# A mixers' input written as one stage, turns moved inside two projections, shared first chunks, a small load moved ahead

**Profiler page.** One profiled execution on the slowest core, in us unless ns is written; L12 is line 12 of the kernel. 1 busy time (PEld: TensorE's weight loads), 2 busy tenths in 40 slices (PEclk: granted clock), 3 DMA queues, 4 the chain that ended last, 5 costly groups with the idle time before them and its releaser, 6 DMA issues. The chain is left out here.

```text
span 3234.3 us, 31668 instructions
## 1 busy us (share of the span) xinstructions
PE 2534.7 (78%) x10713; PEld 1787.0 (55%) x10713; DVE 1902.9 (59%) x3749; ACT 868.0 (27%) x2183; POOL 1321.5 (41%) x977
## 2 busy tenths in 40 slices
PE   6998988987898879788799789996201336999995
PEld 4667887775666777777567654442100335444442
DVE  5664343433311872520356489999988999555555
ACT  3532333212121551311232223333100337111111
POOL 0003233342322114221000247777877884555554
PEclk9998998998899889889765899998655557999998
DMA  3221000221223003121000289999999996999998
GB/s 120 78 66 40 14 14 28 79 79 54 65 91 104 1 1 98 60 77 54 1 4 1 87 298 379 374 370 357 339 376 356 328 326 204 387 388 398 399 401 332
DMA packets 215626, 584.39 MB, mean 181 GB/s; under 512 B 21944, under 2 KB 75608, under 8 KB 215344
## 3 DMA queue, kind: packets, MB, share of 16 engines
q0 software_dynamic: 110592, 402.70, 33.5%
q1 hardware_dynamic: 104880, 179.76, 16.1%
HBM read 580.22 MB, written 2.18 MB: 180 GB/s over the span
## 5 line engine op out<-in xcount | busy, mean ns | idle before, releaser
L2615 POOL DMA_INDIRECT expert_weights<-in_peer_u,expert_ids x384 | 465.3, 1212 | 156.8 <-issue 112.2
L2672 DVE CUSTOM_DVE_ANT_0 expert_weights<-expert_weights,xn 128x1024 f32<-128x1024 f32 x384 | 458.7, 1225 | 55.0 <-DMA expert_weights<-in_peer_u,expert_ids 51.3
L2864 PE MATMUL ex_lone<-expert_weights,ex_diag 128*128 128x512 f32 x512 | 242.3, 629 | 45.7 <-ACT ex_diag L2769 45.7
L2893 PE MATMUL qu_qp<-weights_raw,expert_weights 128*128 128x512 f32 x512 | 245.0, 601 | 9.6 <-DMA weights_raw<-in_peer_v 8.2
L2893 PE MATMUL qu_sp<-weights_raw,expert_weights 128*128 128x512 f32 x512 | 240.6, 592 | 0.0
L2864 PEld LDWEIGHTS ex_lone<-expert_weights,ex_diag 128*128 128x128 f32 x512 | 101.8, 203 | 176.0 <-issue 172.2
L2758 ACT ACTIVATE ex_small<-expert_dots 128x1 f32<-128x1 f32 x256 | 51.2, 200 | 544.4 <-DVE expert_dots L2672 537.0
L2893 PEld LDWEIGHTS qu_qp<-weights_raw,expert_weights 128*128 128x128 f32 x512 | 92.9, 189 | 145.1 <-issue 80.2
L2615 POOL DMA_INDIRECT expert_weights<-in_peer_v,expert_ids x128 | 141.0, 1101 | 62.3 <-issue 33.9
L2893 PEld LDWEIGHTS qu_sp<-weights_raw,expert_weights 128*128 128x128 f32 x512 | 97.3, 190 | 122.5 <-issue 122.5
L2877 PE MATMUL ex_build<-consts,expert_keys 128*128 128x128 f32 x4 | 1.4, 447 | 195.3 <-DVE expert_gates L2684 195.3
(11 more groups left out here) (548 smaller groups left out, 6584.8 us busy)
## 6 DMA issues: line engine op xcount, KB each, us to landing
weights_raw<-in_peer_v SPq DMA_DIRECT2D x128, 512.0 KB, 6.6
weights_raw<-in_a_w_in SPq DMA_DIRECT2D x24, 1024.0 KB, 5.4
weights_raw<-in_b_w_in SPq DMA_DIRECT2D x16, 1024.0 KB, 5.2
weights_raw<-in_peer_query SPq DMA_DIRECT2D x16, 1024.0 KB, 6.7
weights_raw<-in_w_in SPq DMA_DIRECT2D x14, 1024.0 KB, 5.2
weights_raw<-in_a_w_out SPq DMA_DIRECT2D x8, 1024.0 KB, 5.0
weights_raw<-in_b_w_out SPq DMA_DIRECT2D x8, 1024.0 KB, 5.1
expert_weights<-in_peer_u,expert_ids POOLq DMA_INDIRECT x384, 6.2
```

The source lines that it names most:

```text
L2615: nc.gpsimd.indirect_dma_start(out=row, out_offset=None, in_=table, in_offset=bass.IndirectOffsetOnAxis(ap=ids[:, tile, s:s + 1], axis=0)) ...
L2672: nc.vector.tensor_tensor_reduce(u, u, xn[:, tile, :], 1.0, 0.0, ALU.mult, ALU.add, dot[:, tile % 2, s:s + 1]).then_inc(dotted, 1)
L2864: last = nc.tensor.matmul(acc[FIRST][half][:, :], diag[:, s % DIAGS, :], v_row(FIRST, s)[:, half * 512:(half + 1) * 512], start=False, sto ...
L2893: last = nc.tensor.matmul(acc[tile][half][:, :], w_t[:, k, b, :], v_block(b)[:, half * 512:(half + 1) * 512], start=False, stop=b == BLOCK ...
```

**Starting point.**

| | us |
|---|---|
| median of three runs | 3235.53 |
| lowest and highest | 3227.89, 3237.36 |
| the profiled execution, its time | 3236.09 |
| its span in the trace | 3234.3 |

**Computes.**

```python
# first_block
x = x + gated_deltanet_mixer(rms_norm(x), a_w_in, a_conv, ..., a_w_out)      # "delta"
x = x + swa_sink_mixer(rms_norm(x), b_w_in, ..., b_sinks, b_w_out, k, v)     # "window"
# second_block, 16 meta tokens put in front: 528 rows
z = rms_norm(h) @ w_in                        # 3600 columns
mq, mk, mv, mo, mi, mf, fq, fk, fv, ff = split(z)
qk = silu(causal_conv4(concat(mq, mk)))
y_m = mlstm(qk, mv, mo, mi + b_i, mf + b_f)   # gates: running sums and maxima of mi, log_sigmoid(mf)
y_f = forgetting_attention(fq, fk, fv, ff)    # logits + c[t] - c[s], c = cumsum(log_sigmoid(ff))
h = h + concat(y_m, y_f) @ w_out
h = h + peer(rms_norm(h), ...)                # 16384 experts, 128 chosen per token
```

**Change tried.** Six edits, in the order of the program:

1. `stage_delta_in` writes the gate rows to `scratch` itself, three chunks before its end; the write and the wait at the head of `stage_delta_chunks` go.
2. `split_first` is new: ACT rounds the first piece of an unsplit input, which `split_whole` did on DVE. `stage_delta_out` and `stage_proj_n` with `whole` now have a shared opening, with 1024 of 2048 columns for ACT and POOL. In "do" POOL's power stands behind its first split, and the DVE step that it needs stands behind `split_whole`.
3. In "wa" the sinks' load stands ahead of the three tables.
4. `stage_turn` is gone. `stage_proj_turned` turns four tiles at a time inside the projection; ACT rounds straight out of PSUM, DVE subtracts out of PSUM. It serves "ob" and "o2". PSUM banks of the products: 4 instead of 8.
5. The five stages of the mixers' input become one, `stage_mixer_in` ("mi"), over 14 chunks. The split's second part is made by DVE for every chunk but the first's 512 columns, in place of POOL. The gates' products stand behind the third tile, their chain of steps between the tiles, their transposes behind the thirteenth. Temporary rows lie in `y` and `so`.
6. `negc` is filled by DMA: one row of DRAM for each head, read by all partitions, issued at the head of `stage_mlstm`.

```diff
@@ Split
-    def split_lo(self, pool):
-        ...
+    def split_opening(self, pool):
+        pool.wait_ge(self.opened_hi, 1)
+        self.lower(0, slice(0, self.POOL))
+    def split_rest(self, pool):
+        pool.wait_ge(self.hi_ready, 1)
+        self.lower(1)
...
@@ stage_delta_in, SP
                 core.ring.order(sp, split.w, c, c % 2)
+                if c == chunks - 3:
+                    sp.wait_ge(vdone, 9)
+                    sp.wait_ge(adone, 2)
+                    sp.dma_start(bass.AP(scratch.tensor, 0, [[2 * T, HA], [T, 2], [1, T]]), rows[:, :, :]).then_inc(rows_out, 16)
@@ stage_delta_chunks, SP
-            sp.dma_start(bass.AP(scratch.tensor, 0, [[2 * T, HA], [T, 2], [1, T]]), rows[:, :, :]).then_inc(rows_out, 16)
-            sp.wait_ge(rows_out, 16)
             for h in range(HA):
@@
+def split_first(nc, whole, parts, first):
+    nc.scalar.activation(parts[0][:, 0:4, :], whole[:, 0:4, :], ACT.Copy).then_inc(first, 1)
@@ stage_delta_out
-        split = Split(nc, core, ctx, "do")
+        split = Split(nc, core, ctx, "do", True, 1024)
...
         def _(pool):
+            split.split_opening(pool)
             pool.wait_ge(meaned, 1)
             nc.gpsimd.tensor_tensor(rstd[:, 1, :], ...ALU.pow).then_inc(rooted, 1)
-            split.split_lo(pool)
+            split.split_rest(pool)
...
         def _(act):
-            for b in range(2):
-                split.split_hi(act, 0, b)
+            split.open_scalar(act)
+            split_first(nc, whole, h_t, h_first)
+            split.split_hi(act, 0, 1)
@@ stage_window_attention, SP
+            sp.dma_start(snk[:, :], sinks.partition_broadcast(P)).then_inc(loaded, 16)
             for n in range(3):
                 table.load(sp, scratch, biases[1][:, 8 * n:8 * n + 8, :], 8 + 8 * n, bias_landed[1 + n])
-            sp.dma_start(snk[:, :], sinks.partition_broadcast(P)).then_inc(loaded, 16)
@@
+def stage_proj_turned(nc, core, tag, src, emit):
+    ...
+        def _(pe):
+            turn(0)
+            split.wait_opened(pe)
+            for c in range(w.chunks):
+                if c < w.parts:
+                    pe.wait_ge(h_split, 4 * c + 4)
+                    if c + 1 < w.parts:
+                        turn(c + 1)
+                products_n(nc, pe, w, split, h_t, X_COLS, ps, c, free, product, spent)
+    ...
+        def _(dve):
+            split.open_vector(dve)
+            for k in range(n):
+                dve.wait_ge(h_hi, k + 1)
+                nc.vector.tensor_tensor(h_t[1][:, k, :], tp[k % 4][:, :], h_t[0][:, k, :].bitcast(F32), ALU.subtract).then_inc(h_split, 1)
@@
+def stage_mixer_in(nc, core, h_t, w_in, taps, mqk, fqk, vm, vf, so, y, mrow, acol, emcol, scratch):
+    ...
+        def _(sp):
+            for c in range(2, N):
+                ...
+                core.ring.order(sp, chunks[c][0], chunks[c][1], c % 2)
+                if c == column_chunks:
+                    sp.wait_ge(vstep, 7)
+                    sp.dma_start(bass.AP(scratch.tensor, 0, [[T2, HF], [1, T2]]), nc8).then_inc(rows_out, 16)
+    ...
+        def _(pe):
+            for n in range(NT):
+                project(n)
+                if n == 2:
+                    gate_products()
+                if n == 12:
+                    turn_gates()
+            for c in range(column_chunks, N):
+                multiply(c)
+    ...
+        def _(dve):
+            nc.vector.memset(wg, 0.0).then_inc(g_zeroed, 1)
+            ...
+            for n in range(NT):
+                if n < NC:
+                    convolve(n)
+                if n % 2:
+                    split_lo(n // 2 + 2)
+                if n == 0:
+                    dve.wait_ge(g_loaded, 48)
+                    split_small(nc, dve, wg, wp, g_split)
+                if n == 4:
+                    gate_slopes()
+                if n == 8:
+                    gate_sums()
@@ stage_mlstm, SP
+            sp.dma_start(negc[:, :, :], bass.AP(scratch.tensor, 0, [[0, P], [T2, HF], [1, T2]])).then_inc(rows_landed, 16)
```

More of the change, by code:

```diff
@@ L1210, in split_hi @@
         def split_hi(eng):
-            for c in range(0 if whole is not None else 1 if beside is None else 2, w.chunks):
+            for c in range(1 if beside is None else 2, w.chunks):
                 if c >= 2:
@@ L1217, in _ @@
         def _(act):
[L1218 to L1219 removed]
+            split.open_scalar(act)
+            if whole is not None:
+                split_first(nc, whole, h_t, h_first)
             if beside is not None:
@@ L1828, in _ @@
+            for n in range(2):
+                sp.wait_ge(split_ready, N - 2 + n)
+                core.ring.order(sp, after, n, n)
+            sp.wait_ge(rows_out, 16)
+        @block.gpsimd
+        def _(pool):
+            pool.wait_ge(opened_hi, 1)
+            nc.gpsimd.tensor_tensor(split.lo[0][:, 0:opening], core.ring.raw[0][:, 0:opening], split.hi[0][:, 0:opening].bitcast(F32),
+                                    ALU.subtract).then_inc(opened_rest, 1)
         @block.tensor
         def _(pe):
-            pe.wait_ge(split, 2)
@@ new lines, in multiply @@
+            def multiply(c):
+                g, part = group_of(c)
+                hi, lo = halves(c)
+                for i, (rows, col) in enumerate(groups[g]):
+                    u = first_unit[g] + i
+                    if part == 0 and u >= 6:
+                        pe.wait_ge(taken, u - 5)
+                    elif part == 0 and u >= 2:
+                        pe.wait_ge(kept, 2 * NT - 5 + u)
+                    for k in range(4):
+                        kk = 4 * part + k
+                        last = matmul_parts(nc, unit_ps[u % 6][0:rows, :], (h_t[0][:, kk, col:col + rows], h_t[1][:, kk, col:col + rows]),
+                                            (hi[:, k, :], lo[:, k, :]), kk == 0, kk == KD - 1)
+                    if part:
+                        last.then_inc(whole, 1)
+                if part == 0:
+                    last.then_inc(spent, 1)
@@ L1865, in _ @@
+            for c in range(column_chunks, N):
+                g, part = group_of(c)
+                if part:
+                    for i, (rows, col) in enumerate(groups[g]):
+                        act.wait_ge(whole, first_unit[g] + i + 1)
+                        emit(g, i, rows, unit_ps[(first_unit[g] + i) % 6][0:rows, :]).then_inc(taken, 1)
+                if c + 2 < N:
+                    split_hi(c + 2)
         @block.vector
         def _(dve):
-            nc.vector.memset(wg[:, :, :], 0.0).then_inc(zeroed, 1)
```

462 lines of the change are left out of this document (253 added, 209 removed).

**Predicted.** PE bounds the projection stages, with time lost at seams between them; 61 + 1 + 8.5 + 8.5 + 1.4 + 3.4 + 8.7 + 1.8 = 94.3 us off 3236.1 gives 3141.8, predicted 3142, range 3106 to 3168.

**After the run.** New time over old: 0.9704, so faster.

| | before | after |
|---|---|---|
| median | 3233.85 us (4 runs, 3227.89 to 3237.36) | 3136.23 us (4 runs, 3126.26 to 3146.60) |
| profiled execution, its span | 3236.09, 3234.3 | 3137.72, 3135.9 |
| mean granted TensorE clock | 0.856 | 0.863 |

The ratio is 0.9704, with a 95% interval of 0.9676 to 0.9731: 97.6 us less by the medians, where 94 were forecast. One more run of before came to the first three, which is why its median moved.

What follows compares the result with a forecast made beforehand.

Steps and rivals of the forecast that it cites:

- Mixers' input: First product of "pm" to first matmul of "ml": one dense row of products, 242.8 to 181.7 us, 61 us less.
- Rival 2: In "mi": PE starved at twelve chunk boundaries because DVE makes the split late, 24 to 36 us back, 3166 to 3178; 11%.
- rival 3: In "mi": TensorE's clock stays at 1.2 GHz through the new row of products, 134 us, so 3276; 2%.
- 0 to 3, I take 1: Head of "ml": entered from dense products with the clock up, 1 us less, between 0 and 3.
- "ob" and "o2": Turn inside the projection: 8.5 us less in "ob" (5 if the clock still falls and DVE is held up), 8.5 in "o2".
- "do" and "oa": Shared openings: "oa" 1.4 us less; "do" 4.9 less at its first product, 1.5 given back, so 3.4 less.
- a cold start: Start of a product stage, TensorE at 1.2 GHz: costs about 2.3 us, from a 5 us stretch of "ob".
- The sinks: Head of "wa": the 16 KB load lands ahead of the tables, 8.7 us less, or 7 if a table is late.
- The gate rows: Head of "dc": the read of `dc_rows` no longer stands behind the write, 1.8 us less, or 1.
- off the wait, so off the stage: In "dc": the 1.8 us saved on the wait for the gate rows was counted whole in the sum.
- Rival 1: "fa" keeps its clock at 2.4 GHz and DVE becomes the bound: about 38 us less again, 3104; 8%.
- The lock between DVE and POOL: Shared openings: DVE operations with two SBUF inputs and POOL exclude each other; "oa" gains 1.4 us, without the lock 2.8.

Runs made afterwards that it cites:

- the second time: The changed kernel executed once more, unchanged, to see what repeats: 3140.51 us.

**Why the prediction was right, and where not.**

**The sum.** Forecast 94.3 us less, in stages that end at peer; measured there 94.4 and, the second time, 89.8. Part of that closeness is luck, since single terms missed by up to 2.6 us in both directions, and "ml" alone differs by 4.6 us between two executions of the same program. The lower bound was added up wrong: the low ends of the terms give 76, not 79. The stated range held it all the same.

**Mixers' input: right.** 61 forecast, 60.8 and 61.1 measured. The stretch takes 181.9 us where I summed 181.7: the narrow products and the nine transposes 102.7 (101.9 in the sum), the wide ones 78.3 (77.9), the end 0.9 where I took 1.9 for both ends. The claim that nothing waits was right, with 6 us of room at the tightest of the 13 chunk boundaries rather than 3. One of them: the second part that DVE begins at 1404.07 is there at 1406.4, and PE takes it up at 1413, with the first of the wide products. With POOL's slower splits in its place the room is still 4 us, and they cost nothing. Rival 2 falls with that, and rival 3 with the clock of 1.00 all through.

**"ml": the step "0 to 3, I take 1" failed in kind.** The level at entry is worth 3.0 us, which the first two matmuls (2.04 to 1.09) understate, as the low level lasts longer than they do. But "entered with the clock up" doesn't last. In eight of the eleven profiles the clock falls early in the same stage, on top of the late spell that every profile has, and the stage is 4.4 to 7.9 us longer. It did not in two of the three where "ml" was entered cold. The term was -3.1 in the first execution and +1.6 in the second. What decides between them isn't settled: the code is the same, and I found no row that differs ahead of the fall.

**"ob" and "o2": right in size, not in mechanism.** 8.5 each forecast; 9.1 and 8.4 measured in "ob", 8.6 and 10.3 in "o2". The forecast said that the clock no longer falls in "ob". In the first execution it does, right behind PE's 2.50 us of waiting; in the second and in most others it is low from inside "wa" on. What was gained is that the low level ends 0.2 to 1.2 us into the products, where before it lasted 5.8. And the run with all turns ahead shows that the transposes between the chunks, which I took to be cheaper there than ahead, are not.

**"do" and "oa": the openings right, what follows not.** 5.0 and 1.5 measured at the openings, 4.9 and 1.4 forecast. As whole stages, up to the last product, "do" is 4.0 us shorter (3.4 forecast) and "oa" 0.6 (1.4 forecast). In "do" the power on POOL gave back little: it took 5.43 us in place of 6.34, its split ended earlier than I summed, and PE lost 0.3 to 0.4 us behind the first 48 products, not 1.5. What came in its place is the low level, which lasts 4.9 us into the products of "do" and lasted 3.3 before. In "oa" products that were the same work took 1.0 us longer. Here is the first stretch of "oa" before:

```profile
664.80:669.80 5.00, 4.98 (x14) 3.99 (x15) 4.97 (x2) 0.00 (x0) 5.00 (x1) 0.62 0.64 210
```

And the first two after:

```profile
658.20:663.20 5.00, 4.96 (x12) 3.93 (x13) 5.00 (x1) 0.00 (x0) 4.32 (x1) 0.50 0.48 186
663.20:668.20 5.00, 5.00 (x22) 4.09 (x21) 4.93 (x4) 0.00 (x0) 0.00 (x0) 0.91 0.63 210
```

The clock rises 3.8 us into the products before, and 5.9 after. I took 2.3 us for a cold start everywhere, from 5 us of "ob". By the same ratio it is 1.7 here before and 2.7 after. The run with the power first leaves "oa" alone and edits the stage ahead: its products took 88.5 there, 89.6 in all others but one (89.0, without POOL's openings, where the opening of "oa" differs too). What sets it no run shows. That is the term that was mis-sized.

**The sinks: right,** 8.4 against 8.7, and 8.2 when put back. 

**The gate rows: right at the place, wrong for the sum.** DVE's first step in "dc" comes 4.0 us after PE's first matmul in place of 5.8, the 1.8 forecast. PE's next row, counted from its first, begins 1.75 us sooner. Before (first matmul at 265.19):

```profile
278.50 6.50 PE L926 MATMUL dc_pa<-dc_m,dc_lv 128*128 128x128 f32 x32 [7.88 <-POOL dc_lv L1031]
```

After (first matmul at 264.59):

```profile
276.15 6.79 PE L860 MATMUL dc_pa<-dc_m,dc_lv 128*128 128x128 f32 x32 [6.13 <-POOL dc_lv L965]
```

But "dc" as a whole takes 275.5 and 276.2 in place of 276.0, and 274.7 to 276.5 in the thirteen profiles with this edit. Matched one by one, counted from the stage's first, PE's matmuls come 2.8 us sooner at 80 us of the stage, 1.7 at 90, and 0.4 from 125 on. In the stretch from 80 to 135 us the granted clock is 0.97 before and 0.92 after, and PE is busy for 50.7 and 53.2 us with the same work (374 and 375 matmuls). So the step "off the wait, so off the stage" failed: the gain was lost further on, where the clock is lower.

**Rival 1 fell** in the changed kernel: "fa" takes 142.1 as before, at 0.50 for most of it. (Over the 125 us that the prediction names PE is busy for 96%, not 100%.) Its price of 38 us is borne out only by a sum: at 1.00 PE has 82 us of work there and DVE is busy for 90, so at best the stage ends some 50 us sooner. No run had that without extra work. The Trainium skill, TensorE: Matmul & The Clock Gate, section "A second HAM failure mode: psum-queue depth-cycling", has such short idle moments of PE make the level swing. The runs with extra matmuls agree in part: with no idle moment the level held for 155 us, and behind moments of 0.6 and 0.8 us it fell. But it had held behind two of 0.6, and once down it did not swing back for over 100 us.

**The lock between DVE and POOL** carried the sums of the openings, and held: 3.44 us for 2.29 in "do", and up to 5.0 for 0.77 in the convolution. These are DVE instructions with two inputs in SBUF. The 5.52 us that the prediction shows for it is a CAST, which has one, so it is evidence for the waiting and not for a rule on two inputs. The Trainium skill, SBUF — State Buffer, section "SBUF: two separate sides", calls the port pair exclusive for the whole instruction, and the trace agrees in both places.

**What to carry to other kernels.**

Where a stage holds nothing but matmuls, count the seams: five stages in a row took 61 us more than one, most of it between their products, and the engines that seemed to need the seams had 40% of their time free or more. A small load that someone waits for belongs ahead of the large ones on its queue; that was one moved line for 8 us. And a few microseconds gained at the head of a long stage are only a gain if the clock further on stays as it is, so compare the whole length of the stage.

**What the runs showed of the hardware that I had not expected.**

- "ml" at one time keeps 2.4 GHz for its first 41 us (54.0 us in all) and at another falls to 1.2 GHz from 8 to 18 us (58.6), with the same program. An early fall came in eight of eleven profiles, and a late one, 10 to 17 us long, in all fourteen.
- In "fa" the low level is a trap. In the run with one extra matmul a unit PE is busy for 5.00 of 5 us at 0.50 for over 100 us and the clock doesn't rise, while in the product stages it rises within 6 us of the same busy share. Adding 80 us of useless matmuls to a stage of 142 made it only 20.7 longer, and 49 of them, most where DVE is late, made it 10.9 shorter.
- Peer, with the same code, took 1364.7 to 1389.2 us in fourteen profiled executions, a spread of 24.5 us; the four runs of the changed kernel lie within 20.3.
